# First layer's down projection moved to twin tiles with block products: a two-layer encoder on one core

## The chip, the cores and the metric

The kernel runs on one core of one Trainium2 chip. Its time is the device time of one execution in microseconds (us). Engines: TensorE (PE, with weight loads as PEld), VectorE (DVE), ScalarE (ACT), GpSimd (POOL) and SyncE (SP, which issues nearly all DMAs).

## The reference

Two residual layers over x of 256 x 2048 in float32. Each adds a mixer (two attentions with one input and one output projection) and a feed-forward part. The part of this case is the last line.

```python
for layer in range(DEPTH):                     # DEPTH 2, D_MODEL 2048, SEQ 256, FFN_HIDDEN 5632
    xn = rms_norm(x, attn_norm[layer])
    x = x + (mixer_ab(xn, ...) if layer % 2 == 0 else mixer_cd(xn, ...))
    xn = rms_norm(x, ffn_norm[layer])
    x = x + (jax.nn.silu(xn @ w_gate[layer]) * (xn @ w_up[layer])) @ w_down[layer]
```

## The kernel before

Every large product is made of matmuls with a 128x128 stationary and a 128x512 moving operand. A float32 operand is split into a high part (fp32r) and the rest (low), and one product takes three matmuls (`unit`, L777 to L780; `three`, L902 to L904): high by high, high by low, low by high. The activations lie turned in SBUF (`xt_hi`, `xt_lo` for the 16 chunks of the stream, `ht_hi`, `ht_lo` for the 44 chunks of the hidden vector). The weights come by SP in units of two chunks, 256 rows by 512 columns, into a ring of four slots (`w_raw`). Of each unit ScalarE copies the high part (`split`, L1019), VectorE subtracts for the low one (`split`, L1418), and TensorE uses both. A load waits until VectorE has split the unit four before (`lo_ready`), ScalarE until TensorE has used the unit four before (`unit_used`). So ScalarE and VectorE are up to LEAD = 3 units ahead of TensorE, and each engine takes its instructions in the written order.

A plain unit is 2 chunks x 2 token blocks x 3 = 12 matmuls. Where two output tiles of 512 columns are made side by side (a twin), units of tile 0 and tile 1 alternate, and for some double chunks p the 8 block products are made as 7 (`seven_products`, L911; Strassen's scheme): sums of the weight blocks (`weight_sums`, four VectorE operations at L1832 to L1837, on `t_raw`), of the activations (`row_sums`, L1805 to L1811), each split again (`sums_hi`, `sum_lows` at L1846, `row_lows` at L1816), then 21 matmuls into banks of their own. At the end of such products `combine` (L1897 to L1906, eight VectorE operations) puts them together. Before this change the gate and up projections of both layers and the down projection of layer 1 (`twin_tiles`) are made so; that of layer 0 (`down_tile`) is four tiles in a row, 24 units each, all in the first two PSUM banks.

When a tile of layer 0's down projection is done, its late work follows, three units behind: `residual_add` (L1446, two halves by token block, into `stage[0]`, each counting `acc_free`), `turn` (L1460, four quarters of four 32x256 transposes, one after each of four splits), `residual_ssq` and `residual_hi` on ScalarE (L1053, L1070), `residual_lo` on VectorE (L1486). These write `xt_hi` and `xt_lo`, from which layer 1's input projection reads: its unit k needs chunks 2k and 2k+1. The first unit of a tile waits for `acc_free` at all but the last half add before it:

```python
if first:
    pe.wait_ge(acc_free[pair], use * TOK + (tok + 1 - TOK))
```

The late work of tile 3, the last one, stands in the first units of layer 1 (k = 2 to 6).

## Time and profile before

| | us |
|---|---|
| median of 3 runs (2084.47 to 2087.18) | 2086.71 |
| profiled execution | 2080.63 |
| its span, first to last instruction | 2078.8 |
| layer 0's down projection in it | 794.18 to 1033.54 |
| layer 1's down projection in it | 1842.01 to 2074.93 |

A matmul's duration in the profile (0.39) holds the time in which it overlaps the next one; the step from start to start counts. Idle time of an engine stands in brackets with what ended it. A line of the kernel is written L1418; lines of helpers are shared by all who call them.

### The profile page before, as it was taken

The page shows a single profiled execution, that of the slowest core. Times are in us where ns is not written, and L with a number is a line of the kernel's source. Part 1 is how long each engine was busy: PE and PEld are TensorE (multiplying, and loading weights), DVE is VectorE, ACT ScalarE, POOL GpSimd, SP SyncE. Part 2 cuts the span into 40 slices and gives each one's busy share as a digit, 9 for nine tenths or more (in the row PEclk, how much of TensorE's full clock was granted, in tenths as well). Part 3 has the DMA queues.
Part 4 walks back from the last instruction along what each step waited for, and adds up shares of the span by engine and source line. Part 5 has one row for each costly group of instructions (what it writes and reads, how often), then busy time and mean ns, then how long its engine had stood idle before and what let it go on. Part 6 is the DMA issues. An engine that isn't in the chain of part 4 may idle for free.

```text
span 2078.8 us, 26999 instructions
## 1 busy us (share of the span) xinstructions
PE 2068.8 (100%) x9168; PEld 1709.3 (82%) x9168; DVE 1600.6 (77%) x2157; ACT 1097.3 (53%) x1424; POOL 76.4 (4%) x85
## 2 busy tenths in 40 slices
PE   9999999999999999999999999999999999999999
PEld 7888888788888888888888888888888888888887
DVE  5777668788888886665576777597888888888887
ACT  6555555555555554444455566555555555555453
POOL 0100011000000000000011000010000000000000
PEclk9999999999999999999999999999999999999999
DMA  8788666667677776656677774667767677766664
GB/s 275 223 269 253 210 207 203 212 213 232 204 239 225 223 221 216 198 187 205 195 233 238 236 225 153 202 194 224 216 214 224 202 245 219 233 221 200 221 200 158
DMA packets 250989, 450.54 MB, mean 217 GB/s; under 512 B 17808, under 2 KB 50704, under 8 KB 250896
## 3 DMA queue, kind: packets, MB, share of 16 engines
q1 hardware_dynamic: 248448, 445.15, 68.3%
q10 hardware_dynamic: 2448, 4.21, 0.6%
q8 instruction: 51, 0.84, 0.2%
q14 instruction: 42, 0.34, 0.1%
HBM read 421.76 MB, written 27.53 MB: 216 GB/s over the span
## 4 chain that ended last, share of the span: by engine, by line
PE 91%; DVE 3%; DMA 3%; issue 1%; ACT 1%; SPq 0%; POOL 0%; DVEq 0%; ACTq 0%
PE psum L902 17%; PE psum L904 17%; PE psum L903 17%; PE psum L777 12%; PE psum L780 12%; PE psum L778 12%; PE psum L831 1%; PE psum L845 1%; DVE w_lo L1418 1%; DMA w_raw<-in_ab_w_in 1%; DMA w_raw<-in_w_up 1%; DMA w_raw<-in_w_down 1%; DMA block_dram<-turn_sb 1%; PE psum L797 0%; ACT w_hi L1019 0%
## 5 line engine op out<-in xcount | busy, mean ns | idle before, releaser
L1019 ACT ACTIVATE w_hi<-w_raw 128x1024 fp32r<-128x1024 f32 (+1 forms) x700 | 732.0, 1050 | 812.5 <-PE psum L904 362.0
L1418 DVE TENSOR_TENSOR w_lo<-w_raw,w_hi 128x1024 fp32r<-128x1024 f32 (+1 forms) x700 | 835.0, 1207 | 349.1 <-ACT w_hi L1019 342.5
L902 PE MATMUL psum<-w_hi,xt_hi 128*128 128x512 f32 x1168 | 454.6, 389 | 0.0
L903 PE MATMUL psum<-w_lo,xt_hi 128*128 128x512 f32 x1168 | 454.5, 389 | 0.0
L904 PE MATMUL psum<-w_hi,xt_lo 128*128 128x512 f32 x1168 | 454.5, 389 | 0.0
L902 PEld LDWEIGHTS psum<-w_hi,xt_hi 128*128 128x128 f32 x1168 | 219.2, 188 | 45.7 <-DVE w_lo L1418 0.2
L903 PEld LDWEIGHTS psum<-w_lo,xt_hi 128*128 128x128 f32 x1168 | 219.2, 188 | 45.6
L904 PEld LDWEIGHTS psum<-w_hi,xt_lo 128*128 128x128 f32 x1168 | 219.3, 188 | 45.4
L777 PE MATMUL psum<-w_hi,xt_hi 128*128 128x512 f32 x604 | 243.2, 403 | 0.8 <-ACT stages L1215 0.8
L777 PE MATMUL psum<-w_hi,ht_hi 128*128 128x512 f32 x608 | 240.7, 396 | 0.0
L780 PE MATMUL psum<-w_hi,ht_lo 128*128 128x512 f32 x608 | 236.9, 390 | 0.0
L778 PE MATMUL psum<-w_lo,ht_hi 128*128 128x512 f32 x608 | 236.7, 389 | 0.0
L780 PE MATMUL psum<-w_hi,xt_lo 128*128 128x512 f32 x604 | 235.7, 390 | 0.0
L778 PE MATMUL psum<-w_lo,xt_hi 128*128 128x512 f32 x604 | 235.3, 390 | 0.0
L780 PEld LDWEIGHTS psum<-w_hi,ht_lo 128*128 128x128 f32 x608 | 114.1, 188 | 24.2
L780 PEld LDWEIGHTS psum<-w_hi,xt_lo 128*128 128x128 f32 x604 | 113.4, 188 | 24.6
L778 PEld LDWEIGHTS psum<-w_lo,ht_hi 128*128 128x128 f32 x608 | 114.2, 188 | 23.5
L777 PEld LDWEIGHTS psum<-w_hi,ht_hi 128*128 128x128 f32 x608 | 114.2, 188 | 23.5
L777 PEld LDWEIGHTS psum<-w_hi,xt_hi 128*128 128x128 f32 x604 | 113.4, 188 | 24.1 <-DVE w_lo L1418 1.2
L778 PEld LDWEIGHTS psum<-w_lo,xt_hi 128*128 128x128 f32 x604 | 113.5, 188 | 23.4
L904 PE MATMUL psum<-w_hi,ht_lo 128*128 128x512 f32 x286 | 111.3, 389 | 0.0
L903 PE MATMUL psum<-w_lo,ht_hi 128*128 128x512 f32 x286 | 111.3, 389 | 0.0
(217 smaller groups left out, 2187.0 us busy)
## 6 DMA issues: line engine op xcount, KB each, us to landing
w_raw<-in_w_gate SPq DMA_DIRECT2D x176, 512.0 KB, 4.5
w_raw<-in_w_up SPq DMA_DIRECT2D x176, 512.0 KB, 4.4
w_raw<-in_w_down SPq DMA_DIRECT2D x168, 512.0 KB, 4.7
w_raw<-in_cd_w_in SPq DMA_DIRECT2D x80, 512.0 KB, 4.2
w_raw<-in_ab_w_in SPq DMA_DIRECT2D x71, 512.0 KB, 4.9
block_dram<-turn_sb SPq DMA_DIRECT2D x40, 512.0 KB, 4.9
w_raw<-in_ab_w_out SPq DMA_DIRECT2D x32, 512.0 KB, 4.6
w_raw<-in_cd_w_out SPq DMA_DIRECT2D x32, 512.0 KB, 3.9
```

The lines of the kernel that those rows point to most:

```text
L777: nc.tensor.matmul(acc, hi[:, chunk, ts], w_hi[:, slot, c, :], start=first and c == 0, stop=False)
L778: nc.tensor.matmul(acc, hi[:, chunk, ts], w_lo[:, slot, c, :], start=False, stop=False)
L780: mm = nc.tensor.matmul(acc, lo[:, chunk, ts], w_hi[:, slot, c, :], start=False, stop=end)
L831: mm = nc.tensor.matmul(o_bank(), vt[:, kt, vh * DH:vh * DH + DH], pt, start=kt == 0, stop=kt == TOK - 1)
L845: mm = nc.tensor.matmul(dst, query(kind, h, tok), keys(kind, kh), start=True, stop=True)
L902: nc.tensor.matmul(acc, a_hi, b_hi, start=start, stop=False)
L903: nc.tensor.matmul(acc, a_hi, b_lo, start=False, stop=False)
L904: return nc.tensor.matmul(acc, a_lo, b_hi, start=False, stop=stop)
L1019: nc.scalar.activation(w_hi[:, slot, 0:n, :], w_raw[:, slot, 0:n, :], ACT.Copy).then_inc(hi_ready, 1)
L1418: nc.vector.tensor_tensor(w_lo[:, slot, 0:n, :], w_raw[:, slot, 0:n, :], w_hi[:, slot, 0:n, :].bitcast(F32), ALU.subtract).then_inc(lo_rea ...
```

## The change

Layer 0's down projection is made as two twins of tiles 0, 1 and 2, 3. Units alternate for p = 0 to 15, then come six units of the twin's first tile and six of its second: 44 positions, the first tile ends at position 37, the second at 43. Double chunks 6, 9, 12 and 15 of each twin go by seven products, at positions 12, 18, 24 and 30. Their buffers lie in places that are free then: sums of weights in a new `low_t_raw` and in chunks 8 to 15 of `xt_hi` and `xt_lo`, sums of activations in `probs` and in `stage[1]`. `combine` stands after the split at position 34 and adds into `x_res`; `residual_add` waits for it. The late work moves: for the first tile of a twin the add and the quarter turns stand at positions 40 to 43, the high copies at position 0 and the low parts at position 1 of what follows (the second twin, or layer 1's first tile); for tile 1 they stand at positions 2 to 7 of the second twin; for tile 3 where they were. Loops over tiles are written out. Nothing else changes but counts and names.

```diff
@@ -50,21 +50,21 @@
-DOWN_UNITS = [(k, 2) for k in range(0, 20, 2)] + [(k, 1) for k in range(20, 24)] + [(k, 2) for k in range(24, HC, 2)]
-DU = len(DOWN_UNITS)
-
 PAIRS = HC // 2
-SEVEN = ((6, 9, 12, 15, 18), (3, 6, 9, 12, 15, 18))
-SEVENS = [(d, p) for d in range(2) for p in SEVEN[d]]
-PLAIN_END = 19
-TWIN_UNITS = [(j, p) for p in range(PLAIN_END) for j in range(2)]
-TWIN_UNITS += [(j, p) for j in range(2) for p in range(PLAIN_END, PAIRS)]
-TU = len(TWIN_UNITS)
-TWIN_END = [max(i for i, (tile, _) in enumerate(TWIN_UNITS) if tile == j) for j in range(2)]
-SEVEN_END = 2 * SEVEN[0][-1] + 1
+SEVEN = (((6, 9, 12, 15), (6, 9, 12, 15)), ((6, 9, 12, 15, 18), (3, 6, 9, 12, 15, 18)))
+SEVENS = [[(d, p) for d in range(2) for p in of_layer[d]] for of_layer in SEVEN]
+LOW_QUADS = len(SEVENS[0])
+PLAIN_END = (16, 19)
+TWIN_UNITS = [[(j, p) for p in range(end) for j in range(2)] + [(j, p) for j in range(2) for p in range(end, PAIRS)]
+              for end in PLAIN_END]
+TU = 2 * PAIRS
+TWIN_END = [[max(i for i, (tile, _) in enumerate(units) if tile == j) for j in range(2)] for units in TWIN_UNITS]
+SEVEN_END = [2 * of_layer[0][-1] + 1 for of_layer in SEVEN]
...
@@ -409,7 +416,10 @@
         up_s_raw = probs[:, 1].rearrange("p t k -> p (t k)").rearrange("p (k n) -> p k n", k=4)
         up_total = probs[:, 2].rearrange("p t k -> p (t k)")
         UP_T = (up_t_raw, up_t_hi, up_t_lo)
-        DOWN_T = (t_raw[:], t_hi_sb[:], t_lo_sb[:])
+        low_t_hi, low_t_lo = (t[:, KC - 8:KC, :].rearrange("p c t -> p (c t)").rearrange("p (k n) -> p k n", k=4)
+                              for t in (xt_hi, xt_lo))
+        DOWN_T = ((low_t_raw[:], low_t_hi, low_t_lo), (t_raw[:], t_hi_sb[:], t_lo_sb[:]))
+        DOWN_S = ((up_a_raw, up_s_raw, low_s_hi[:], low_s_lo[:]), (a_raw[:], s_raw[:], s_hi[:], s_lo[:]))
 
...
@@ -543,7 +565,7 @@
 
         def residual_units(layer, name, n):
             p = ph[name, layer]
-            return p["u"] + (OUT_END[n] + 1 if name == "out" else (n + 1) * DU)
+            return p["u"] + (OUT_END[n] + 1 if name == "out" else TU * (n // 2) + TWIN_END[layer][n % 2] + 1)
 
...
+                    for i, (j, p) in enumerate(TWIN_UNITS[layer]):
+                        if d == 0:
+                            pe.wait_ge(tile_split, split_count(layer, "up", p))
+                        if p not in SEVEN[layer][d]:
+                            plain_unit(d, i, j, p)
+                        elif j == 0:
+                            first = p == SEVEN[layer][d][0]
+                            if first and d == 0:
+                                pe.wait_ge(acc_free[1], TOK * pd["b"])
+                                pe.wait_ge(acc_free[0], TOK * pd["a"])
+                            elif first and layer == 0:
+                                pe.wait_ge(acc_free[0], TOK * (pd["a"] + 2))
+                            elif first:
+                                pe.wait_ge(added, TOK * 2)
+                            seven_products(d == 0, twin_unit(layer, d, i), i % RING, (ht_hi, ht_lo), p, DOWN_T[layer],
+                                           DOWN_S[layer][2:], down_sum(layer, d, p), down_rows(layer, d, p) + 1, first,
+                                           p == SEVEN[layer][d][-1])
...
-            def twin_tiles():
...
+            def twin_tiles(layer):
+                _, raw, high, _ = DOWN_S[layer]
                 for d in range(XT // 2):
+                    for i, (j, p) in enumerate(TWIN_UNITS[layer]):
+                        u = twin_unit(layer, d, i)
+                        seven = p in SEVEN[layer][d]
+                        if seven and j == 1:
                             split_lower(u, i % RING)
                         else:
                             split(u, i % RING)
                         if d == 0:
+                            finish_last(layer, i)
+                        if seven and j == 0:
+                            rows_hi(down_rows(layer, d, p), high, raw, down_sum(layer, d, p))
                             for half in range(2):
+                                sums_hi(down_sum(layer, d, p), half, DOWN_T[layer])
+                        if i == SEVEN_END[layer] + LEAD:
+                            act.wait_ge(seven_used, down_sum(layer, d, SEVEN[layer][d][-1]) + 2)
                             if d:
+                                act.wait_ge(x_combined, 2 * layer + d)
+                            if d and layer == 0:
+                                act.wait_ge(ssq_done, 2 + XT * LN_OF["down", 0])
                             nc.scalar.activation(stage[2][:, 0, :], seven_bank(d, 0), ACT.Copy).then_inc(p1_copied, 1)
+                        if layer == 1 and d == 1 and i in (1, LEAD + 2):
                             store(0 if i == 1 else 1)
+                        if layer == 0 and i == TWIN_END[0][0] + LEAD + 3:
+                            residual_ssq(0, "down", 2 * d)
+                        if layer == 0 and d == 1 and i == 0:
+                            residual_hi(0, "down", 0)
+                        if layer == 0 and d == 1 and i == LEAD + 2:
+                            residual_ssq(0, "down", 1)
+                        if layer == 0 and d == 1 and i == LEAD + 3:
+                            residual_hi(0, "down", 1)
+                if layer == 1:
+                    store(2)
+                    store(3)
...
@@ -1350,6 +1364,8 @@
                         if layer == 0 and u in (5, 6, 12, 13):
                             input_ssq((5, 6, 12, 13).index(u))
                         attention(layer, KU * p + k - LEAD)
+                        if layer == 1 and p == 0 and k == 0:
+                            residual_hi(0, "down", 2)
                         if layer == 1 and p == 0 and k == LEAD + 3:
                             residual_hi(0, "down", XT - 1)
                         if layer == 1 and p == 0 and k == LEAD + 2:
...
@@ -1440,10 +1439,13 @@
                 dve.wait_ge(ssq_done, n + XT * LN_OF[name, layer])
                 if name == "out" and isinstance(n, int) and 1 <= n <= 2:
                     dve.wait_ge(blocks_ready, mixers[layer].move0 + len(mixers[layer].qk_tiles) + n)
+                if name == "down":
+                    dve.wait_ge(x_combined, n // 2 + 1)
                 pair, use = residual_use(layer, name, n)
                 for tok in range(TOK):
                     tok_done(pair, tok, use + 1, residual_units(layer, name, n))
-                    ins = nc.vector.tensor_tensor(stage[0][:, tok, :], ACC[pair][:, tok, :],
+                    acc = plain_bank(n // 2, n % 2, tok) if name == "down" else ACC[pair][:, tok, :]
+                    ins = nc.vector.tensor_tensor(stage[0][:, tok, :], acc,
                                                   x_res[:, tok, bass.ds(n * N, N)], ALU.add)
                     ins.then_inc(acc_free[pair], 1)
 
...
-            def twin_tiles():
...
+            def twin_tiles(layer):
+                a_of, s_of, high, low = DOWN_S[layer]
                 for d in range(XT // 2):
+                    for i, (j, p) in enumerate(TWIN_UNITS[layer]):
+                        seven, ahead = p in SEVEN[layer][d], p + 1 in SEVEN[layer][d]
                         if d == 0:
+                            finish_last(layer, i)
+                        if layer == 1 and d == 1 and i == LEAD - 1:
                             output_add(1)
+                        if layer == 0 and d == 1 and i == LEAD - 1:
+                            residual_add(0, "down", 1)
+                        if layer == 0 and i == TWIN_END[0][0] + LEAD:
+                            residual_add(0, "down", 2 * d)
+                        u = twin_unit(layer, d, i)
+                        if not seven or j == 0:
                             split(u, i % RING)
+                        if seven and j == 0:
+                            row_lows(down_rows(layer, d, p), s_of, high, low)
+                            sum_lows(down_sum(layer, d, p), DOWN_T[layer])
+                        if seven and j == 1:
                             split_lower(u, i % RING)
+                        if ahead and j == 0:
+                            row_sums(down_rows(layer, d, p + 1), p + 1, (ht_hi, ht_lo), a_of, s_of)
+                        if ahead and j == 1:
+                            weight_sums(u + 1, (i + 1) % RING, down_sum(layer, d, p + 1), DOWN_T[layer])
+                        if i == SEVEN_END[layer] + LEAD:
+                            combine(layer, d)
+                        if layer == 0 and d == 1 and LEAD - 1 <= i < LEAD + 3:
+                            turn(0, "down", 1, i - LEAD + 1)
+                        if layer == 0 and 0 <= i - TWIN_END[0][0] - LEAD < 4:
+                            turn(0, "down", 2 * d, i - TWIN_END[0][0] - LEAD)
+                        if layer == 0 and d == 1 and i == 1:
+                            residual_lo(0, "down", 0)
+                        if layer == 0 and d == 1 and i == LEAD + 4:
+                            residual_lo(0, "down", 1)
+                    if layer == 1:
+                        output_add(2 * d)
+                if layer == 1:
+                    output_add(XT - 1)
...
@@ -1968,6 +1985,8 @@
                         if layer == 0 and p == 1 and k == 5:
                             mean_square(0)
                         attention(layer, KU * p + k - LEAD)
+                        if layer == 1 and p == 0 and k == 1:
+                            residual_lo(0, "down", 2)
                         if layer == 1 and p == 0 and LEAD - 1 <= k < LEAD + 3:
                             turn(0, "down", XT - 1, k - LEAD + 1)
                         if layer == 0 and p == 1 and k == 0:
...
                 up_tile(layer, UP_LAST, False, True, NINTH, TWIN)
 
-                def down_tile(n, first):
-                    for k, (_, nch) in enumerate(DOWN_UNITS):
-                        if first:
-                            finish_last(layer, k)
-                        elif k == LEAD - 1:
-                            residual_add(layer, "down", n - 1)
-                        split(n * DU + (pd["u"] + k), k % RING, nch)
-                        if not first:
-                            if LEAD - 1 <= k < LEAD + 3:
-                                turn(layer, "down", n - 1, k - LEAD + 1)
-                            if k == LEAD + 4:
-                                residual_lo(layer, "down", n - 1)
-
-                if layer == 1:
-                    twin_tiles()
-                    continue
-                down_tile(0, True)
-                with dve.Fori(0, XT - 1) as j:
-                    down_tile(j + 1, False)
+                twin_tiles(layer)
 
 
         @block.gpsimd
```

On VectorE, around the first units of layer 1 (w_lo from w_raw is a split, stages from psum and x_res the add, STREAM_TRANSPOSE a quarter turn, xt_lo from turn_sb the low parts), in the kernel before, from the last two splits ahead of tile 3's add on:

```order
L1418 TENSOR_TENSOR w_lo<-w_raw,w_hi 128x1024 x2
L1446 TENSOR_TENSOR stages<-psum,x_res 128x512 x2
L1418 TENSOR_TENSOR w_lo<-w_raw,w_hi 128x1024
L1460 STREAM_TRANSPOSE turn_sb<-stages 32x8x32 x4
L1418 TENSOR_TENSOR w_lo<-w_raw,w_hi 128x1024
```

And there in the changed kernel, from tile 2's add on:

```order
L1448 TENSOR_TENSOR stages<-psum,x_res 128x512 x2
L1417 TENSOR_TENSOR w_lo<-w_raw,w_hi 128x1024
L1462 STREAM_TRANSPOSE turn_sb<-stages 32x8x32 x4
L1417 TENSOR_TENSOR w_lo<-w_raw,w_hi 128x1024
L1462 STREAM_TRANSPOSE turn_sb<-stages 32x8x32 x4
L1417 TENSOR_TENSOR w_lo<-w_raw,w_hi 128x1024
L1462 STREAM_TRANSPOSE turn_sb<-stages 32x8x32 x4
L1417 TENSOR_TENSOR w_lo<-w_raw,w_hi 128x1024
L1462 STREAM_TRANSPOSE turn_sb<-stages 32x8x32 x4
L1417 TENSOR_TENSOR w_lo<-w_raw,w_hi 128x1024 x2
L1488 SCALAR_TENSOR_TENSOR xt_lo<-turn_sb,gain_x,xt_hi 128x256 x4
L1448 TENSOR_TENSOR stages<-psum,x_res 128x512 x2
```

All of tile 2's late work now stands directly ahead of tile 3's add; the two splits before its low parts are those of layer 1's units 0 and 1.

On ScalarE at the same place (w_hi the high copy of a unit, xt_hi the high copies of a tile), in the changed kernel, from the copy ahead of `combine` on:

```order
L1125 ACTIVATE stages<-psum 128x512
L1020 ACTIVATE w_hi<-w_raw 128x1024 x9
L1054 ACTIVATE stages,ssq<-stages 128x512 x2
L1020 ACTIVATE w_hi<-w_raw 128x1024
L1071 ACTIVATE xt_hi<-turn_sb,gain_x 128x256 x4
L1020 ACTIVATE w_hi<-w_raw 128x1024 x5
L1054 ACTIVATE stages,ssq<-stages 128x512 x2
```

The high copies of tile 2 stand between the high copies of layer 1's units 0 and 1. In the kernel before, the six unit copies up to tile 3's squares stand there without a break.

## Rows read from the trace of the kernel before

**Rows 1.** The page: its span, the engines' busy time, and TensorE's granted clock in slices.
```profile
span 2078.8 us, 26999 instructions
...
PE 2068.8 (100%) x9168; PEld 1709.3 (82%) x9168; DVE 1600.6 (77%) x2157; ACT 1097.3 (53%) x1424; POOL 76.4 (4%) x85
...
PEclk9999999999999999999999999999999999999999
```
**Rows 2.** Busy time by stretch: layer 0's down projection, layer 1's two twins.
```profile
core 0: us, PE busy (x) PEld busy (x) DVE busy (x) ACT busy (x) POOL busy (x), PEclk, DMA share, GB/s
794.18:1033.54 239.36, 239.36 (x1057) 198.20 (x1056) 143.30 (x175) 106.35 (x130) 5.57 (x3) 1.00 0.62 198
1842.01:1959.55 117.54, 117.21 (x514) 96.03 (x513) 97.01 (x127) 60.89 (x70) 0.00 (x0) 1.00 0.65 205
1959.55:2074.93 115.38, 115.38 (x511) 95.53 (x509) 96.99 (x126) 56.62 (x60) 0.00 (x0) 1.00 0.58 189
```
**Rows 3.** What TensorE waited for in the whole span (us, times, longest).
```profile
PE psum L902 <- DVE w_lo L1852: 2.4, 3, 1.2
```
**Rows 4.** Timeline of TensorE in layer 1's first double chunk (start, us).
```profile
1891.42 0.39 PE L904 MATMUL psum<-w_hi,ht_lo 128*128 128x512 f32 x1
1892.14 0.50 PE L902 MATMUL psum<-w_hi,s_hi 128*128 128x512 f32 x1 [0.33 <-DVE w_lo L1852]
```
**Rows 5.** Timeline of VectorE behind the end of layer 0's last down tile.
```profile
1032.48 0.69 DVE L1446 TENSOR_TENSOR stages<-psum,x_res 128x512 f32<-128x512 f32 x1 [1.80 <-PE psum L780]
1033.74 0.69 DVE L1446 TENSOR_TENSOR stages<-psum,x_res 128x512 f32<-128x512 f32 x1 [0.57 <-PE psum L780]
1034.35 1.22 DVE L1418 TENSOR_TENSOR w_lo<-w_raw,w_hi 128x1024 fp32r<-128x1024 f32 x1
1035.48 1.77 DVE L1460 STREAM_TRANSPOSE turn_sb<-stages 32x256 f32<-32x256 f32 x4
...
1043.37 1.23 DVE L1418 TENSOR_TENSOR w_lo<-w_raw,w_hi 128x1024 fp32r<-128x1024 f32 x1
1044.63 1.79 DVE L1460 STREAM_TRANSPOSE turn_sb<-stages 32x256 f32<-32x256 f32 x4
1046.45 1.23 DVE L1418 TENSOR_TENSOR w_lo<-w_raw,w_hi 128x1024 fp32r<-128x1024 f32 x1
1047.60 1.67 DVE L1486 SCALAR_TENSOR_TENSOR xt_lo<-turn_sb,gain_x,xt_hi 128x256 fp32r<-128x256 f32 x4
1049.18 0.15 DVE L1493 TENSOR_REDUCE msq<-ssq 128x2 f32<-128x8 f32 x1
1049.25 1.22 DVE L1418 TENSOR_TENSOR w_lo<-w_raw,w_hi 128x1024 fp32r<-128x1024 f32 x1
```
**Rows 6.** Timeline of TensorE at the start of layer 1.
```profile
1033.54 0.39 PE L777 MATMUL psum<-w_hi,xt_hi 128*128 128x512 f32 x1
```
**Rows 7.** Timeline of ScalarE there.
```profile
1046.46 1.71 ACT L1070 ACTIVATE xt_hi<-turn_sb,gain_x 128x256 fp32r<-128x256 f32 x4 [3.44 <-DVE turn_sb L1460]
1048.07 3.11 ACT L1019 ACTIVATE w_hi<-w_raw 128x1024 fp32r<-128x1024 f32 x3
```
**Rows 8.** Timeline of VectorE before layer 1's first double chunk.
```profile
1884.61 0.69 DVE L1832 TENSOR_TENSOR t_raw<-w_raw 128x512 f32<-128x512 f32 x1 [3.10 <-issue]
...
1891.40 0.68 DVE L1852 TENSOR_TENSOR w_lo<-w_raw,w_hi 128x512 fp32r<-128x512 f32 x1
```
**Rows 9.** Timeline of VectorE in layer 1's first combining, first and last of eight.
```profile
1944.16 0.69 DVE L1897 TENSOR_TENSOR x_res<-stages,x_res 128x512 f32<-128x512 f32 x1 [1.15 <-ACT stages L1120]
...
1948.62 0.69 DVE L1906 TENSOR_TENSOR x_res<-stages,x_res 128x512 f32<-128x512 f32 x1
```
**Rows 10.** The loads of w_down, from issue to landing.
```profile
DMA to landing us min/median/max: 2.9/4.7/8.6
```
**Rows 11.** Timeline of VectorE from row sums to the next split.
```profile
1896.75 0.68 DVE L1805 TENSOR_TENSOR a_raw<-ht_hi,ht_lo 128x512 f32<-128x512 f32 x1
...
1898.53 1.22 DVE L1418 TENSOR_TENSOR w_lo<-w_raw,w_hi 128x1024 fp32r<-128x1024 f32 x1
```
**Rows 12.** From the chain that ended last, in order of time.
```profile
1875.59 6.49 DMA w_raw<-in_w_down
```

More of the change, by code:

```diff
@@ L285, in encoder @@
         w_lo = sb("w_lo", [P, RING, UC, N], F32R)
-        stages = sb("stages", [P, 4, TOK, N])
+        with ExitStack() as whole:
+            stages = sb("stages", [P, 4, TOK, N], c=whole)
+        sb("stage0_pad", [P, TOK, N])
+        low_s_hi = sb("low_s_hi", [P, 4, P], F32R)
+        low_s_lo = sb("low_s_lo", [P, 4, P], F32R)
+        sb("stage23_pad", [P, 2, TOK, N])
         stage = [stages[:, k] for k in range(4)]
@@ L296, in encoder @@
                 mask_d = sb("mask_d", [P, TOK, 2, SEQ], BF16, c=cd)
-        up_s_hi = sb("up_s_hi", [P, UP_QUADS, 4, P], F32R)
-        up_s_lo = sb("up_s_lo", [P, UP_QUADS, 4, P], F32R)
+        with ExitStack() as rows:
+            up_s_hi = sb("up_s_hi", [P, UP_QUADS, 4, P], F32R, c=rows)
+            up_s_lo = sb("up_s_lo", [P, UP_QUADS, 4, P], F32R, c=rows)
+        low_t_raw = sb("low_t_raw", [P, 4, N])
         with ExitStack() as ab:
@@ L456, in turned_chunk, with twin_unit @@
             return turn_sb[:].rearrange("p a (t c i) -> p t a c i", t=TOK, c=4)[:, :, :, c, :]
-        def twin_unit(d, i):
-            return ph["down", 1]["u"] + TU * d + i
+        def twin_unit(layer, d, i):
+            return ph["down", layer]["u"] + TU * d + i
         def t_bank(f):
@@ L971, in plain_unit @@
                     if p == 0 and j == 0 and d:
[L972 to L973 removed]
+                        pe.wait_ge(combined, down_combination(layer, d) + 1)
+                    pe.wait_ge(lo_ready, twin_unit(layer, d, i) + 1)
+                    end = TWIN_END[layer][j]
                     for tok in range(TOK):
@@ L976, in plain_unit @@
                             mm = own(plain_bank(d, j, tok), (ht_hi, ht_lo), p, c, tok, w_hi[:, i % RING, c, :], w_lo[:, i % RING, c, :],
[L977 to L978 removed]
+                                     p == 0 and c == 0, i == end and c == UC - 1)
+                        if i == end and tok == 0:
                             mm.then_inc(acc_done[0], 1)
                     mm.then_inc(unit_used, 1)
[L982 to L998 removed]
@@ L1000, in down_tile @@
-                def down_tile(n, first):
-                    for k, (c0, nch) in enumerate(DOWN_UNITS):
-                        if first:
-                            pe.wait_ge(tile_split, split_count(layer, "up", (c0 + nch - 1) // 2))
-                        unit(n * DU + (pd["u"] + k), k % RING, ht_hi, ht_lo, range(c0, c0 + nch), 0, n + pd["a"],
-                             k == 0, k == DU - 1)
-                down_tile(0, True)
-                with pe.Fori(0, XT - 1) as j:
-                    down_tile(j + 1, False)
+                for d in range(XT // 2):
+                    for i, (j, p) in enumerate(TWIN_UNITS[layer]):
+                        if d == 0:
+                            pe.wait_ge(tile_split, split_count(layer, "up", p))
[13 more added lines that the diff above has]
+                                           p == SEVEN[layer][d][-1])
```

151 lines of the change are left out of this document (39 added, 112 removed).

## The prediction

> **What bounds the kernel now.** I read the page first: TensorE's matmul row fills the whole span, with the granted clock at full level (2.4 GHz) in every slice [rows 1]. Then the stretches: the four down tiles of layer 0 take 239.36 us for 4 x 44 x 2 x 3 = 1056 matmuls of 128x512 [rows 2], a step of 0.2267 us with nothing lost. TensorE is the bound there, and all that it does not issue is saved; since it never waits there, no term below can be a gain. The same rows give the second measure: layer 1's down projection has twin tiles already. Its first twin should take 513 x 0.2267 = 116.28 us and takes 117.54, so it loses 1.26; its second should take 509 x 0.2267 = 115.37 and takes 115.38, so it loses nothing. Last the waits: over the whole span TensorE waits for VectorE's weight splits for only 2.4 us, the longest 1.2 [rows 3]. So the matmuls are few enough only if VectorE stays ahead, and the question is where the change makes it late.
>
> **What goes.** A double chunk over two tiles is 2 x 2 x 2 products of 3 matmuls, 24; by seven products it is 21. Eight of them save 24 matmuls x 0.2267 = 5.44 us. Nothing hides this: it is the whole possible gain, 0.26%. The 16 one-chunk units of layer 0 become 8 of two chunks with the same matmuls. The loop over tiles is now written out; layer 1's twins are too, and its second one loses nothing, so I cost that at nothing.
>
> **First twin, same double chunks.** Positions 6, 9, 12 and 15 stand behind the same late work of the last hidden tiles in both layers. I take layer 1's 1.26 us as it is (0.9 to 1.6: the largest wait there is 0.72 - 0.23 = 0.49 [rows 4]).
>
> **Where the late work of a tile comes.** A finished tile costs VectorE an add in two halves, four quarter turns, and four low parts; ScalarE the high copies between. In the trace [rows 5]: a half add 0.69, a split 1.13 to 1.25 from start to start, a quarter turn 1.8, the low parts 1.58. Six units of TensorE are 6 x 12 x 0.2267 = 16.32 us. Before, tiles end 24 units apart. Now the two tiles of a twin end 6 units apart (positions 37 and 43), and 6 splits and one tile's late work are about 6 x 1.2 + 1.2 + 7.2 + 1.6 = 17.2 us. VectorE cannot finish the first tile's late work before the second ends.
>
> **Start of layer 1 (the largest loss).** The first unit of layer 1 waits for the first half add of tile 3 (count acc_free), which stands on VectorE behind tile 2's low parts. Set 0 at the end of tile 2's last unit, as 1033.54 in [rows 5, 6]. Four splits and four turns bring VectorE to +12.91 (1046.45). The high copies start there and ScalarE's next split at +14.53 (1048.07) [rows 7]; it stood behind these copies, and VectorE's split follows at +15.71 (1049.25). The low parts start 1.15 later, +16.86; they take 1.58, so the add starts at +18.44 and ends at +19.13. TensorE comes 0.06 later (1891.40 + 0.68 to 1892.14 [rows 4, 8]). It wanted to go at 16.32, so it waits 2.87 us. Before, the add ended at 1033.17, 0.37 ahead of need: no wait. Bounds: 2.4, if VectorE's splits run at 1.13 throughout (4 x 0.12 less), and 3.4, if as much is added. Queued behind that add are the split of unit 2 and the turns of tile 3; they keep their distance to TensorE, which is late by as much, so I cost the rest of this stage at nothing.
>
> Is VectorE on time at position 40? The combining after position 34 takes eight operations, 1944.16 to 1949.3 or 5.1 us [rows 9]; five plain units follow, each with 2.72 - 1.2 = 1.5 us to spare, 7.5 in all. So yes.
>
> **Second twin, units 5 to 7.** The same chain delays tile 1's add, but there TensorE does not wait for it: the plain banks of the second twin were freed by the combining. It only shifts VectorE. The add starts at 18.44 - 16.32 = 2.12, its second half 0.61 later, the split of unit 2 at 3.33, where [rows 5] have it at 0.81: 2.52 late. In those rows the splits of units 5, 6 and 7 end at 1044.60, 1047.68 and 1050.47, and TensorE needs them at 1047.15, 1049.87 and 1052.59: 2.55, 2.19 and 2.12 to spare. So TensorE loses 2.52 - 2.12 = 0.40 (0 to 0.9).
>
> **Second twin, first double chunk.** VectorE starts the split of unit 7 at 15.71 + 2.52 = 18.23, then come tile 1's low parts; units 8 and 9 are split by 18.23 + 1.13 + 1.58 + 2.26 = 23.2. Only then may the load of unit 13 be issued. It lands 4.7 later by the median [rows 10], at 27.9; VectorE has split 10 and 11 and made the row sums (1.78 [rows 11]) by 23.2 + 2.3 + 1.8 = 27.3. From the first weight sum to TensorE's go it takes 1884.61 to 1892.14 = 7.53 [rows 4, 8], so 35.4. TensorE stands there at 12 x 2.72 + 0.40 + 1.36 = 34.4. It waits 1.0. With the fastest load (2.9) VectorE itself decides, 27.3, and it is 0.4; with the 6.49 us load that stood before layer 1's first double chunk [rows 12] it is 2.8. I take the median's. For the three double chunks behind it, 0.3 (layer 1 has 0 in its second twin; the upper end 0.6).
>
> **The sum.** -5.44 + 1.26 + 2.87 + 0.40 + 1.02 + 0.30 = +0.41 us. The profiled execution took 2080.63 (span 2078.8 and 1.8 around it), so 2081.0; the median of the runs shown is 2086.71, 6.1 above it, so the difference goes onto the median: 2087.1. The ends of the terms give -5.44 + 0.9 + 2.4 + 0 + 0.4 + 0 = -1.7 and -5.44 + 1.6 + 3.4 + 0.9 + 2.8 + 0.6 = +3.9.
>
> **Rivals.** 1. The gain comes nearly whole: the late work does not reach TensorE. For it: layer 1's second twin carries six double chunks and loses nothing [rows 2]. Against: that twin has output adds and no turns. Then -5.44 + 1.26 = -4.18, 2082.5, just at the bound of 0.2%, about 4.2 us, below which a measurement of this kernel cannot tell a difference from none.
> 2. Slower: the loads never catch up in the second twin. Each double chunk needs two landed units before VectorE can begin its sums, and a late VectorE issues its loads in a bunch. If each of the four waits the 2.8 of a 6.49 us load, the sum is -5.44 + 1.26 + 2.87 + 0.40 + 11.2 = +10.3, 2097.0. It decides over 0.2% from 1.27 us a double chunk on. For it: in layer 1 three of the first twin's double chunks wait. Against: there the first wait is the largest, and the later ones shrink.
> 3. The gap of 2.9 us at the start of layer 1 is longer than any wait in [rows 3], all of which passed at the full clock [rows 1]. If the clock fell to 1.2 GHz, each matmul would take 0.2267 more; two units, 24 matmuls, give 5.44 and 2092.6; from 17 matmuls on it is over 0.2%. The Trainium skill (TensorE: Matmul & The Clock Gate, "Why this matters for your kernels") says that an idle gap of some length between bursts of matmuls sends the array back to half its clock, which speaks against the change; no run here shows a gap that did.
> That the change does less than it says I give nothing: the changed code issues 7 x 3 matmuls at each of the eight places.
>
> **How the numbers follow.** Forecast 0.81, rival 1 0.10, rival 2 0.06, rival 3 0.03. The forecast's own range with the runs' own scatter of about 1.4 is 2083.6 to 2092.0; its ends are unlikely together, so 2084 to 2090.3. The low end goes to 2083.3 for rival 1, the high end to 2090.5; rivals 2 and 3 stay out. Faster by over 0.2% takes half of rival 1: 0.05. Slower takes rivals 2 and 3, less a small part of 2 that stays under the bound: 0.08. The rest, 0.87, is no change.
>
> **What would show it.** Right: 24 matmuls fewer; an idle TensorE of 2.4 to 3.4 us before the first matmul of layer 1, ended by VectorE's add into stages; a shorter wait before the first double chunk of the second twin, ended by a low split; the first twin like layer 1's. Wrong: layer 1's first matmul directly behind the last of layer 0, or waits before every double chunk, or a granted clock under 1.00 after the gap.

## The result and the profile after

The changed kernel is slower: 2092.39 us (median of 20) against 2082.94 for the kernel before, ratio 1.0041 with a 95% interval of 1.003 to 1.0052, which is about 8.5 us. The prediction of 2087.1 (2083.3 to 2090.5) was wrong: it forecast no measurable change. The 2086.71 that it built on is the median of three runs; that of all twenty is 3.8 lower. So the time was missed by 5.3 us, the change (+0.41) by 8: the base hid a third of the miss, by chance. The profiled execution took 2089.98.

The page after, against [rows 1]: 24 matmuls fewer, TensorE's share no longer whole, 57 us more of VectorE, no slice visibly slow.

```profile
span 2088.1 us, 26592 instructions
...
PE 2070.3 (99%) x9144; PEld 1704.7 (82%) x9144; DVE 1657.3 (79%) x2261; ACT 1112.9 (53%) x1442; POOL 76.4 (4%) x85
...
PEclk9999999999999999999999999999999999999999
```

Busy time by stretch (layer 0's two down twins, cut at 915.45, some six matmuls into the second one, which starts at 913.99; both together; and a piece of layer 1's start), against [rows 2]:

```profile
core 0: us, PE busy (x) PEld busy (x) DVE busy (x) ACT busy (x) POOL busy (x), PEclk, DMA share, GB/s
794.65:915.45 120.80, 119.18 (x524) 97.83 (x523) 98.14 (x133) 62.66 (x76) 1.85 (x1) 1.00 0.66 204
915.45:1038.17 122.72, 117.22 (x511) 94.98 (x510) 104.25 (x148) 60.25 (x73) 3.73 (x2) 1.00 0.59 191
794.65:1038.17 243.52, 236.40 (x1033) 192.81 (x1032) 202.40 (x280) 122.91 (x149) 5.58 (x3) 1.00 0.63 197
1038.00:1041.42 3.42, 3.25 (x8) 2.60 (x9) 3.38 (x7) 0.00 (x0) 1.87 (x1) 0.50 0.46 132
```

1032 matmuls at 0.2267 would take 233.9; the stretch takes 243.5. So 9.6 us are waited away where 5.44 were saved. What the last row shows cannot be seen in the page's slices: a granted clock of 0.50 (1.2 GHz) over the first eight matmuls of layer 1.

What TensorE waited for, whole span, against [rows 3]; the first row was 2.4 us in 3 waits, the second is new:

```profile
PE psum L912 <- DVE w_lo L1854: 8.5, 12, 1.4
PE psum L787 <- DVE stages L1448: 2.7, 1, 2.7
```

TensorE at the start of layer 1, against [rows 6]:

```profile
1035.10 0.39 PE L914 MATMUL psum<-w_hi,ht_lo 128*128 128x512 f32 x1
1038.17 0.77 PE L787 MATMUL psum<-w_hi,xt_hi 128*128 128x512 f32 x1 [2.69 <-DVE stages L1448]
1038.74 0.63 PE L788 MATMUL psum<-w_lo,xt_hi 128*128 128x512 f32 x1
1039.16 0.63 PE L790 MATMUL psum<-w_hi,xt_lo 128*128 128x512 f32 x1
...
1041.83 0.39 PE L787 MATMUL psum<-w_hi,xt_hi 128*128 128x512 f32 x1
```

The first matmul comes 3.07 after the last one, 2.85 more than a step. From there the step is 0.42 to 0.57, and 0.30 at the edge; at 1041.83 it is 0.23 again. Above a step of 0.2267 that costs 0.34 + 6 x 0.20 + 0.07 = 1.6 us. VectorE there, against [rows 5]: tile 3's add (1037.34) stands behind tile 2's low parts (1035.76), as forecast.

```profile
1034.62 1.23 DVE L1417 TENSOR_TENSOR w_lo<-w_raw,w_hi 128x1024 fp32r<-128x1024 f32 x1 [1.47 <-ACT w_hi L1020]
1035.76 1.67 DVE L1488 SCALAR_TENSOR_TENSOR xt_lo<-turn_sb,gain_x,xt_hi 128x256 fp32r<-128x256 f32 x4
1037.34 1.28 DVE L1448 TENSOR_TENSOR stages<-psum,x_res 128x512 f32<-128x512 f32 x2
```

The chain of waits into the first double chunk of the second twin (start, us, what), where [rows 4, 8, 12] stood for its terms:

```profile
933.16 1.67 DVE xt_lo L1488 x4
934.83 2.28 DVE w_lo L1417 x2
937.11 0.02 issue
937.12 4.03 DMA w_raw<-in_w_down
941.15 1.38 issue
942.53 0.69 DVE low_t_raw L1834
...
949.40 0.60 DVE w_lo L1854
950.00 1.15 DVE w_lo L1417
951.15 0.02 issue
951.17 7.12 DMA w_raw<-in_w_down
```

The late split releases the load, the load the sums, the sums TensorE. The 4.03 and the 1.38 behind it are one load, cut in two by the chain at the end of VectorE's split: it was issued at 937.12 and landed 5.3 later, 0.08 before the sums. The prediction's chain with 5.32 in place of its 4.7 gives a wait of 1.64; it was 1.68.

```profile
DMA to landing us min/median/max: 5.3/5.3/5.3
```

The last lines of the chain show how this goes on. Late again behind the sums, VectorE makes its splits back to back, and each releases a load: at 951.17, 952.30 and 953.44. They took 7.1 to 7.3 (first line). VectorE sat idle for 3.28 until the second of them had landed (959.52) and began the next sums (second line):

```profile
DMA to landing us min/median/max: 7.1/7.2/7.3
959.60 0.69 DVE L1834 TENSOR_TENSOR low_t_raw<-w_raw 128x512 f32<-128x512 f32 x1 [3.28 <-issue]
```

TensorE's waits before the first two double chunks of this twin:

```profile
950.06 0.50 PE L912 MATMUL psum<-w_hi,low_s_hi 128*128 128x512 f32 x1 [1.41 <-DVE w_lo L1854]
967.14 0.50 PE L912 MATMUL psum<-w_hi,low_s_hi 128*128 128x512 f32 x1 [1.15 <-DVE w_lo L1854]
```

### The profile page after: what moved, and what is told of

Its sections match the earlier page's. It is cut to its first block, busy times and chain, and to the rows that moved or that the text cites. A ratio compares the mean times of both kernels' runs of the same rounds, so it can differ in the third digit from the quotient of the medians.

```text
span 2088.1 us, 26592 instructions
## 1 busy us (share of the span) xinstructions
PE 2070.3 (99%) x9144; PEld 1704.7 (82%) x9144; DVE 1657.3 (79%) x2261; ACT 1112.9 (53%) x1442; POOL 76.4 (4%) x85
## 4 chain that ended last, share of the span: by engine, by line
PE 67%; DVE 17%; DMA 10%; issue 4%; ACT 1%; POOL 0%; SPq 0%; DVEq 0%; ACTq 0%
PE psum L912 13%; PE psum L914 13%; PE psum L913 13%; PE psum L787 9%; PE psum L790 8%; PE psum L788 8%; DVE w_lo L1417 5%; DMA w_raw<-in_w_down 5%; DMA w_raw<-in_w_up 5%; PE psum L855 1%; PE psum L841 1%; DVE t_lo_sb L1848 1%; DVE ht_lo L1848 1%; DVE w_lo L1854 1%; DVE xt_lo L1848 1%
## 5 line engine op out<-in xcount | busy, mean ns | idle before, releaser
L1020 ACT ACTIVATE w_hi<-w_raw 128x1024 fp32r<-128x1024 f32 x684 | 722.1, 1059 | 773.1 <-PE psum L914 347.9
L1417 DVE TENSOR_TENSOR w_lo<-w_raw,w_hi 128x1024 fp32r<-128x1024 f32 x684 | 821.6, 1219 | 271.7 <-ACT w_hi L1020 267.0
L912 PE MATMUL psum<-w_hi,ht_hi 128*128 128x512 f32 x590 | 229.7, 389 | 0.0
L914 PE MATMUL psum<-w_hi,ht_lo 128*128 128x512 f32 x590 | 229.6, 389 | 0.0
L913 PE MATMUL psum<-w_lo,ht_hi 128*128 128x512 f32 x590 | 229.5, 389 | 0.0
L1093 ACT ACTIVATE ht_hi<-stages 128x1024 fp32r<-128x1024 f32 x80 | 84.9, 1061 | 62.1 <-DVE stages L1835 47.0
L787 PE MATMUL psum<-w_hi,ht_hi 128*128 128x512 f32 x256 | 103.7, 405 | 0.0
```

The costliest lines, as they stand in the source:

```text
L787: nc.tensor.matmul(acc, hi[:, chunk, ts], w_hi[:, slot, c, :], start=first and c == 0, stop=False)
L912: nc.tensor.matmul(acc, a_hi, b_hi, start=start, stop=False)
L913: nc.tensor.matmul(acc, a_hi, b_lo, start=False, stop=False)
L914: return nc.tensor.matmul(acc, a_lo, b_hi, start=False, stop=stop)
L1020: nc.scalar.activation(w_hi[:, slot, 0:n, :], w_raw[:, slot, 0:n, :], ACT.Copy).then_inc(hi_ready, 1)
L1093: nc.scalar.activation(high[:, two, :], raw[:, two, :], ACT.Copy).then_inc(th_ready, 1)
```

## The experiments

Times differ by chip (the kernel before has medians of 2077.8 to 2084.5 on five of them), so each run is compared by its ratio to the kernel before on the same chip; "stretch" is layer 0's down projection in the run's one profile, to layer 1's first matmul.

| run | matmuls fewer | stretch, us | ratio, 95% interval |
|---|---|---|---|
| kernel before | 0 | 239.36 | 1 |
| changed kernel | 24 | 243.52 | 1.0041, 1.003 to 1.0052 |
| changed kernel, again | 24 | 241.70 | 1.0044, 1.0025 to 1.0063 |
| e1 bank wait | 24 | 239.31 | 1.0015, 1.0006 to 1.0023 |
| e2 gap filled | 12 | 242.38 | 1.0015, 1.0007 to 1.0024 |
| e3 one each | 6 | 241.29 | 1.0025, 1.0016 to 1.0034 |
| e4 first twin | 15 | 238.36 | 1.002, 1.0006 to 1.0033 |
| e5 from nine | 21 | 236.43 | 1.0006, 0.9996 to 1.0017 |
| e6 apart | 18 | 236.89 | 1.0003, 0.999 to 1.0016 |
| e7 apart, two | 6 | 238.00 | 1.0005, 0.9996 to 1.0014 |
| e8 spread | 21 | 239.33 | 1.0006, 0.9997 to 1.0015 |
| e10 both quiet places | 18 | 235.27 | 0.9988, 0.9979 to 0.9997 |

**e0, the kernel before again**, for its scatter.

> The kernel before, once more, for a second profile of it. Theory A (what the change costs lies in layer 0's down projection and the first units of layer 1): the unchanged stages, the two up projections above all, scatter by 1 to 2 us between two profiles of one kernel, so the 1.8 and 1.0 us by which the changed kernel's up projections were longer are scatter; layer 0's down projection again takes 239.4 us without a wait. Theory B (the change slows the weight loads everywhere): this profile has up projections of 466.3 to 466.9 us again, and a median load of w_down of 4.7 us against 5.3 in the changed kernel.

2078.8 us, stretch 239.36 to the hundredth; the unchanged gate and up stage of layer 0 took 467.99 against 466.83. So a stretch without waits can be read to hundredths from one profile. One with waits cannot (243.52 and 241.70 for the changed kernel below), and the other stages only to a few us.

**e1.** Layer 1's first unit waits for the combining that frees its banks, not for tile 3's add.

```diff
+ if first and free:
+     pe.wait_ge(combined, free)        # free: down_combination(0, 1) + 2
- if first:
+ elif first:
```

> The changed kernel, but layer 1's first unit waits for the combining that read its two banks, not for tile 3's add. Theory A: the gap of 2.85 us at the start of layer 1 goes, and with it the 3.4 us at half clock behind it (1.9 us); up to 1.5 us come back in units 5 to 7 of layer 1, whose splits and low parts are still late. So 3.2 to 4.7 us less than the changed kernel, about 4 to 5 us above the kernel before. Theory B (the clock fall and the gap are not what counts; the change's cost is in the loads): less than 1.5 us gained.

The gap is gone, and the clock is full there:

```profile
791.98:1031.29 239.31, 236.16 (x1033) 192.98 (x1032) 199.63 (x274) 121.72 (x148) 5.58 (x3) 1.00 0.63 198
1031.29:1035.00 3.71, 3.71 (x18) 3.08 (x17) 3.71 (x8) 2.01 (x3) 0.23 (x1) 1.00 0.68 227
```

The waits in the second twin are much as before (1.76 and 1.08 at its first two double chunks), and with those of the first twin they still eat all of the 5.44. Some 1.6 come back at the start of layer 1, about as expected; the most of it, 0.97, in unit 6, behind tile 3's low parts.

**e2.** The gap is kept but filled with 12 matmuls that nobody reads.

```diff
+ pe.wait_ge(combined, down_combination(0, 1) + 2)
+ for _ in range(12):
+     nc.tensor.matmul(psum[:, 3, :], ht_hi[:, 0, 0:P], ..., start=True, stop=True)
```

> The changed kernel with 12 matmuls that nobody reads, 2.7 us of TensorE, put into the gap ahead of layer 1's first unit; the wait itself stays. Theory A: the granted clock stays at full level, and the time is 1.6 to 1.9 us less than the changed kernel's. If the clock did not fall because of the gap: it falls all the same, and the time is the same within 0.5 us.

```profile
1035.38:1039.00 3.62, 3.62 (x17) 3.01 (x17) 3.56 (x7) 0.54 (x1) 1.87 (x1) 1.00 0.42 127
```

Same place, same time until layer 1 starts, but TensorE never idles over 0.2 us there, and the clock stays at 1.00. So the idle time, not the place, lowers it. The mean granted clock of each execution says the same. A fall of 3.41 us to half takes 0.0008 off the mean, so 0.999 or less shows a fall and 1.000 none. There is a fall in 12 of the changed kernel's 20 executions, in 6 of 7 when it ran again and in 9 of 11 of e3, which keep the gap. There is none in the 23 of e1 and e2, nor in 142 of the kernel before, and apart from e8 at most one in each other kernel. So the gap brings the clock down in most executions, not in all.

**e3.** One double chunk in each twin.

```diff
- SEVEN = (((6, 9, 12, 15), (6, 9, 12, 15)), ...
+ SEVEN = (((15,), (15,)), ...
```

> The changed kernel with one double chunk by seven products in each twin of layer 0 (that at position 30), not four: 18 matmuls more, 4.1 us. Theory A (the double chunks and the late work together overload VectorE and its loads): the waits in layer 0's down projection, 6.7 us in the changed kernel's profile, fall under 1 us, and the gap at the start of layer 1 stays at 2.8; net 1 to 2 us less than the changed kernel. Rival (the late work alone makes the waits): they stay at 3 us or more, and the time is 1 to 4 us more than the changed kernel's.

```profile
792.67:1033.96 241.29, 238.55 (x1051) 196.71 (x1050) 164.72 (x208) 111.07 (x131) 5.57 (x3) 1.00 0.63 198
1034.79:1038.20 3.41, 3.41 (x10) 2.63 (x9) 3.35 (x6) 0.00 (x0) 1.65 (x1) 0.50 0.43 117
```

No wait before either double chunk; the gap of 2.85 and the fallen clock stay. The gap belongs to the order of the late work, not to the block products. The ratios of e1, e2 and e3 lie 5.4, 5.4 and 3.3 us below the changed kernel's, where 3.2 to 4.7, 1.6 to 1.9 and 1 to 2 were expected. The changed kernel's own interval is 2 us wide to each side; the stretches and waits decide here, not the ratios.

**The changed kernel again**, beside e4 to e6.

> The changed kernel as it is, on the same chip as the three that run with it. Both theories (T: VectorE is late by the late work of the tiles; C: the clock's fall alone) expect the ratio 1.004 again, within 1.003 to 1.0055. In the profile: an idle TensorE of 2.8 to 3.1 us at the start of layer 1, directly behind it a granted clock of 0.5 for some 3.4 us, and waits of 1.3 to 1.9 us before the first double chunk of the second twin, of 0.5 to 1.6 before the second one. Layer 0's down projection 243 to 244 us.

It repeats: gap 2.85, clock 0.50 behind it, 1.60, 0.84 and 0.70 at the first three double chunks of the second twin, none at the fourth. The stretch, 241.70, is below the range expected: the first twin lost 1.1, not 2.3.

**e4 and e5**, both with e1's wait, leave out the first three double chunks of the second twin, or the first one.

```diff
- SEVEN = (((6, 9, 12, 15), (6, 9, 12, 15)), ...
+ SEVEN = (((6, 9, 12, 15), (15,)), ...          # e4
+ SEVEN = (((6, 9, 12, 15), (9, 12, 15)), ...    # e5
```

> Seven products at 6, 9, 12, 15 in the first twin, at 15 alone in the second; layer 1's first unit waits for the combining only, as in the run with the bank wait. 15 matmuls fewer, 15 x 0.2267 = 3.40 us. Theory T (the waits of the second twin are VectorE's lateness from tile 1's late work, gone by position 30): no wait over 0.3 before double chunk 15 of the second twin; first twin 1.3 to 2.3 as before, units 5 to 7 0.3; layer 0's down projection 239.4 - 3.4 + 1.6 + 0.3 = 237.9 (237.5 to 238.7); ratio 0.9990 to 1.0005 with the 1.6 that the start of layer 1 lost there. Rival F (the first double chunk of a twin waits wherever it stands): 1.3 to 1.8 before double chunk 15, stretch 239.4 or more.

> Seven products at 6, 9, 12, 15 in the first twin, at 9, 12, 15 in the second, and the same bank wait. 21 matmuls fewer, 4.76 us. Theory T: the first double chunk now stands at position 18, six units later; VectorE gains 1.5 us in each plain unit, so it waits under 0.5 there, and the stretch is 239.4 - 4.76 + 1.6 + 0.3 + 0.5 = 237.0 (236.5 to 238). Rival F: 1.3 to 1.8 at position 18, 0.8 to 1.2 at the next, stretch 239.2 or more. Ratio by T 0.9985 to 1.0000, by F 1.0005 to 1.0015.

Neither has a wait before a double chunk of the second twin: only 0.35 and 0.33 at unit 5. A double chunk waits there not for being the first, but for standing 6 positions too near to tile 1's late work. Both ratios lie above theory T's ranges: e4's is 5 us above what its stretch gives, e5's 4, and the start of layer 1 explains only 1.2 of each. That opened the question of e7 and e9.

**e6.** The tiles of a twin end 8 units apart, and the first tile's late work all stands before the twin's end.

```diff
- SEVEN = (((6, 9, 12, 15), (6, 9, 12, 15)), ...
+ SEVEN = (((7, 10, 13), (7, 10, 13)), ...
- PLAIN_END = (16, 19)
+ PLAIN_END = (14, 19)
- if layer == 0 and d == 1 and i == 1:
-     residual_lo(0, "down", 0)
+ if layer == 0 and i == TWIN_END[0][0] + LEAD + 5:
+     residual_lo(0, "down", 2 * d)
```

> The two tiles of a twin end 8 units apart instead of 6 (positions 35 and 43), seven products at 7, 10, 13 of each twin, and all late work of the twin's first tile (add, turns, high copies, low parts) stands in the positions 38 to 43, so that none is left in the next tile. No change of the wait for banks. 18 matmuls fewer, 4.08 us. Theory T: 8 units of TensorE are 21.8 us against 17.2 of work on VectorE, so the last tile's add is in time: under 0.3 us idle at the start of layer 1 (2.85 before), granted clock 1.00 throughout, first double chunk of the second twin waits under 0.8; stretch 239.4 - 4.08 + 1.6 + 0.8 = 237.7 (236.8 to 238.7), ratio 0.9980 to 1.0000. Rival F: the first double chunk of each twin waits 1.3 to 1.8 and the following ones 1 in sum, stretch 239.5 or more, and the gap at the start of layer 1 stays over 1 us.

No gap, clock 1.00, no wait in the second twin. The first twin still loses 1.6, before its second and third double chunks. The ratio, 1.0003 (0.999 to 1.0016), is just above the range of theory T.

**e7, e8, e9.** e6 with other double chunks, twice; and the kernel before with its loop over the last three down tiles written out on SyncE, TensorE, ScalarE and VectorE.

```diff
- SEVEN = (((7, 10, 13), (7, 10, 13)), ...
+ SEVEN = (((13,), (13,)), ...                   # e7
+ SEVEN = (((5, 9, 13), (4, 7, 10, 13)), ...     # e8
- with pe.Fori(0, XT - 1) as j:
+ for j in range(XT - 1):                        # e9, on each of the four
```

> The order of the run with the tiles eight units apart, with seven products at 13 alone in each twin: 6 matmuls fewer, 1.36 us. It asks whether the ratios, which lie up to 3 us above what the profiles' stretch of layer 0's down projection gives, hold a price outside this stretch. Theory W (all that the change costs are TensorE's waits in and right behind the stretch): no wait over 0.3 there, stretch 239.36 - 1.36 = 238.0 (237.9 to 238.4), ratio 0.9990 to 1.0000. Rival O (the twin order or the longer program costs some 3 us elsewhere): the same stretch, but a ratio of 1.0005 to 1.0015.

> The same order, seven products at 5, 9, 13 in the first twin (four double chunks apart instead of three) and 4, 7, 10, 13 in the second: 21 matmuls fewer, 4.76 us. Theory T (VectorE has some 10 per cent to spare at a spacing of three and falls behind only where late work adds to it): first twin loses under 0.5 (1.61 at 7, 10, 13), second under 1.0; stretch 239.36 - 4.76 + 0.3 + 0.5 = 235.4 (234.6 to 236.2), ratio 0.9975 to 0.9990 by W, 0.9990 to 1.0005 by O. Rival F (each double chunk waits for its landed units whatever the spacing): 0.5 or more before each of the last five, stretch 237 or more.

> The kernel before with the loops over its last three down tiles written out on SyncE, TensorE, ScalarE and VectorE, and nothing else. Theory W: nothing changes, ratio 0.9993 to 1.0007, and layer 1's down projection 232.2 to 233.0 as in both profiles of before. Rival O in the form that the longer program costs it: ratio 1.0010 or more, with layer 1's down projection 233.3 to 235 as in the profiles of the changed kernels.

e7 has no wait in the stretch, 1.36 less, and yet 1.0005, the near edge of rival O; its interval reaches into theory W's range too. e8's first twin loses nothing at a spacing of four. Its second twin misses theory T: double chunk 4 stands in the middle of tile 1's late work, and its two waits, with six matmuls between, bring the clock down in mid stretch (3 of its 11 executions show a fall):

```profile
931.95 0.47 PE L912 MATMUL psum<-w_hi,ht_hi 128*128 128x512 f32 x1 [0.79 <-DVE w_lo L1415]
...
935.33 0.50 PE L912 MATMUL psum<-w_hi,low_s_hi 128*128 128x512 f32 x1 [1.76 <-DVE w_lo L1852]
...
936.91 0.63 PE L912 MATMUL psum<-xt_hi,low_s_hi 128*128 128x512 f32 x1
937.34 0.63 PE L913 MATMUL psum<-xt_lo,low_s_hi 128*128 128x512 f32 x1
```

e9 came out at 1.0010 (1.0001 to 1.0019) with a stretch of 239.36: a price outside it, in a kernel that computes the same in the same order.

**e11, e12, e13, e14, e15** split e9's edit: loops written out on VectorE and ScalarE; on SyncE and TensorE; on none; on SyncE; on TensorE.

> The kernel before, the loop over the last three down tiles written out on VectorE and ScalarE alone. Theory O (the longer program makes layer 1's first twin late, through the engines that stand ahead of TensorE there): ratio 1.0007 to 1.0015, layer 1's down projection 233.3 or more, with waits of 0.3 to 1.0 before two or more of its first twin's double chunks. Rival N (the 1.001 was scatter of a few runs): 0.9993 to 1.0005 and 232.2 to 233.0.

> The kernel before, the same loop written out on SyncE and TensorE alone. If what costs is that SyncE's loads or TensorE's program are written out, the ratio is 1.0007 to 1.0015 here and 0.9993 to 1.0005 in the run with VectorE and ScalarE; theory O on VectorE and ScalarE, and rival N, expect 0.9993 to 1.0005 here.

> The kernel before against itself, among kernels that run with it on the same chip: 0.9992 to 1.0008 by all theories. If it comes out at 1.001 too, the comparison's own scatter is as large as the price that the written-out loops seemed to have, and that price falls.

> The kernel before, the loop over its last three down tiles written out on SyncE alone. If SyncE's part made the 1.0013 of the run with both, the ratio is 1.0008 to 1.0020 here and 0.9993 to 1.0007 with TensorE alone; if TensorE's part made it, the other way round; if neither part does (the 1.0013 was scatter, or takes both), 0.9993 to 1.0007 in both.

> The same with the loop written out on TensorE alone: 1.0008 to 1.0020 if TensorE's program is what costs, 0.9993 to 1.0007 if SyncE's is, or if it was scatter.

Without TensorE's loop: 1.0001 (0.9993 to 1.001), 1.0001 (0.9992 to 1.001) and 1.0000 (0.9991 to 1.0009). With it: e9's 1.0010, 1.0013 (1.0005 to 1.0022) and 1.0008 (0.9999 to 1.0017). The three ratios lie apart from the three others, by about 0.001 or 2 us, though each interval alone is wide. On each of the three chips, the mean of the 11 executions with TensorE's loop written out lies above that of all executions of the kernel before and of the runs without it: by 1.6, 2.3 and 1.5 us. It is TensorE's program. The page's DMA part shows only that its instructions come in 55 packets (e15, first row) instead of 51 (e14, second); the changed kernel's come in 55 too:

```profile
q8 instruction: 55, 0.90, 0.2%
```

```profile
q8 instruction: 51, 0.84, 0.2%
```

Where the 2 us are spent stays open. Layer 1's down projection, which e9's and e11's expectations looked at, doesn't tell: it took 233.65 and 233.87 in e13 and e14, which cost nothing, and 233.93 in e9.

That the changed kernels pay these 2 us too is worked out, not measured alone. Stretch, loss at the start of layer 1 and 2 us give a ratio inside the interval for ten of the table's eleven rows under the first, and 1.0025 for e2, whose interval ends at 1.0024. Without the 2 us it is five of eleven.

**e10.** e6 with the two quiet places together.

```diff
- SEVEN = (((7, 10, 13), (7, 10, 13)), ...
+ SEVEN = (((5, 9, 13), (7, 10, 13)), ...
```

> The two places of the earlier runs that showed no wait, put together: tiles eight units apart, seven products at 5, 9, 13 in the first twin and at 7, 10, 13 in the second. 18 matmuls fewer, 4.08 us. Theory T: no wait over 0.3 in the stretch, clock 1.00 throughout, stretch 239.36 - 4.08 = 235.3 (235.2 to 235.9); ratio 0.9980 without any price outside, 0.9985 to 0.9992 with the price of the run with the loops written out (1.001). Rival F: the second twin's 1.5 and more come back, stretch 236.8 or more, ratio 0.9995 to 1.0005.

```profile
791.50:1026.77 235.27, 235.27 (x1039) 194.82 (x1038) 189.97 (x255) 118.00 (x142) 5.58 (x3) 1.00 0.65 200
```

TensorE is busy for the whole stretch, and the saving of 4.09 is that of the 18 matmuls, 18 x 0.2267 = 4.08. The ratio of 0.9988 is 2.5 us faster than the kernel before and some 11 below the changed one; 4.08 less TensorE's 2 is 2.1. It beats both: by little, but its interval leaves 1 out. The loads show what is quiet here. Before the second double chunk of the second twin they were issued at 947.67, 949.82 and 951.18, not 1.13 apart, and took:

```profile
DMA to landing us min/median/max: 4.5/4.6/5.3
```

## Why the prediction was wrong, by its steps

| term, us | predicted | measured | again |
|---|---|---|---|
| matmuls saved | -5.44 | -5.44 | -5.44 |
| first twin | 1.26 | 2.3 | 1.1 |
| start of layer 1, gap | 2.87 | 2.85 | 2.85 |
| its clock | 0 | 1.6 | 1.7 |
| second twin, units 5 to 7 | 0.40 | 0.32 | 0.32 |
| its first double chunk | 1.02 | 1.68 | 1.60 |
| the three behind it | 0.30 | 2.1 | 1.5 |
| TensorE's program | 0 | some 2 (e9, e12, e15) | |

The measured terms sum to +7.4 and +5.6, the ratios say 8.5 and 9.2. What is left lies in stages that scatter by as much from profile to profile.

- **Right:** 24 matmuls; the gap at the start of layer 1 and its cause, 2.87 against 2.85; the shift of units 5 to 7; a wait before the second twin's first double chunk, in size between the median's and the long load's.
- **The step that failed: "For the three double chunks behind it, 0.3 (layer 1 has 0 in its second twin; the upper end 0.6)".** They took 2.1 and 1.5. The row came from a twin without turns and low parts, which cannot show how lateness lasts. The prediction worked out the chain of split, load and sums for the first double chunk and dropped it for those behind. The runs showed that it starts anew at each of them, as the table below has it. This is the bunch of loads of rival 2, at 0 to 1.4 each in place of its 2.8.
- **The first double chunk** was right in its chain; the load took 5.32, not the median's 4.7. Its upper end misread [rows 12]: layer 1's first sums (1884.61) did not wait for that 6.49 us load but for the next one, issued at 1877.25, which took 7.28.
- **The clock, rival 3, was left out of the sum: a second step that failed, for 1.6 where it happens.** The prediction argued that no wait as long had been seen, and gave 0.03. That was a reason for not knowing, not for a low chance: all waits that [rows 3] show at full clock were 1.2 or less, and the gap that the forecast itself put there was 2.9. Its price was overestimated: some 8 matmuls, not 24, and not in every execution. The Trainium skill's rule (TensorE: Matmul & The Clock Gate, "Why this matters for your kernels"), that an idle gap between bursts of matmuls sends the array back to half its clock, agrees with both profiles of the changed kernel and with e3's (0.50 behind 2.85 us); e2 shows the other half.
- **"The loop over tiles is now written out ... I cost that at nothing."** A third step that failed: by the runs with TensorE's loop written out it is about 2 us, a quarter of the loss. That it lies in TensorE's program is shown by the split; why it costs is not. The reason given, that layer 1's written-out twin loses nothing, looked for the price in the stage itself, and the runs have it outside.
- **The first twin** is 2.3 and 1.1 around the 1.26 taken from layer 1: right in kind. Over the six profiles with these four double chunks it is 1.0 to 2.3, 1.6 in the mean. With double chunks four apart it loses nothing (e8, e10). But three apart, the second twin of e6 and e10 loses nothing either, so what else the first twin has against it stays open.

The double chunks behind the first one, in the second twin of four profiles: what the load took whose landing VectorE waited for, and TensorE's wait.

| kernel | second: load, wait | third | fourth |
|---|---|---|---|
| changed | 7.22, 1.42 | 6.29, 0.48 | 6.00, 0.20 |
| changed, again | 6.65, 0.84 | 6.51, 0.70 | 5.58, 0 |
| e1 | 6.93, 1.08 | 5.94, 0.11 | 6.02, 0.22 |
| e2 | 5.88, 0.1 | 6.93, 1.11 | 6.16, 0.35 |

Each wait is, to 0.1 us, what its load took above some 5.8, whatever the wait before it. That is worked out from the changed kernel's lines: the load is issued 2.24 behind TensorE's last start at such a place (950.06 to 952.30), the sums begin 0.08 behind the landing, and TensorE may go 7.54 later (959.60 to 967.14). TensorE itself needs 69 matmuls x 0.2267 = 15.64 from one place to the next, and 15.64 - 2.24 - 0.08 - 7.54 = 5.78. In the second twins without waits (e5, e6, e10) the loads took 4.4 to 5.8.

## What to carry to other kernels

Where a faster form of a product makes its helper engine the tight one, space its uses until the helper regains its lead, and keep them clear of late work: 18 matmuls in quiet places gained where 24 in busy ones lost. A forecast gap on TensorE has to be priced with the clock behind it. Take a term for a busy place from a place that is as busy, not from its quiet twin, and carry a chain of waits on to the next place of its kind.

## What the runs showed of the hardware

- A gap of 2.85 us on TensorE was followed by a granted clock of 0.50 (1.2 GHz) for 3.41 us, 8 to 10 matmuls, in three profiles of three. By the mean granted clock, 27 of the 38 executions of the two kernels with that gap had a fall. Waits of 1.7 us and less that stood alone were not followed by one in any profile; two waits of 0.95 and 1.93 with six matmuls between were (e8, 3 of 11 executions).
- Weight loads of 512 KB that were issued three in a row, 1.13 us apart, took 7.1 to 7.3 (changed kernel, from 951.17 on) and 6.1 to 6.4 (from 968.25 on); single ones just before took 3.9 and 3.7 (issued at 946.56 and 963.64).
- Writing out TensorE's loop over three tiles of a kernel of 2080 us, in unchanged order, cost 0.08 to 0.13% in three runs, and the same on the other engines 0.00 and 0.01%. The Trainium skill (Runtime: NRT & Kernel Launch, "Instruction fetch mechanics") holds the fetching of straight code to be mostly hidden, and taken branches to targets outside the fetched pages to be what stalls. Here the program with more straight code was the slower one; whether fetching is what costs, no run shows.
